# Casting the feed-forward weights in 24 pieces beside the dense attention instead of in three transfers ahead of it

## What was changed

The casts of the three weights are cut in 24 pieces: 8 for each weight, of three of the 22 row groups (the eighth has one). Two pieces are issued in each query block from 0 to 11, once 6 of the block's 16 product steps are done. In blocks 8 to 11 GpSimd scales a piece of the output weight ahead of the two casts. The pieces keep the layout of the source and the partition as the outer axis, where the whole transfers had partition and group merged. What waited for 48 on the semaphore of the casts now waits for 16 x 24.

```diff
@@ sync @@
         e.wait_ge(sem("PV5"), 256)
-        e.wait_ge(sem("wbf"), 48)
+        e.wait_ge(sem("wbf"), 16 * 24)
         for tt in range(4):
             load_x2(1, tt)
@@ gpsimd @@
         e.wait_ge(sem("gkvb"), 16)
-        for dst, src in ((wg_bf, w_gate), (wu_bf, w_up)):
-            e.dma_start(out=dst.rearrange("p j c f -> (p j) (c f)"), in_=src.rearrange("p j c f -> (p j) (c f)")).then_inc(sem("wbf"), 16)
-        e.dma_start(out=wd_bf.rearrange("p j f -> (p j) f"), in_=w_down.rearrange("p j f -> (p j) f")).then_inc(sem("wbf"), 16)
+
+        def casts(q):
+
+            if q >= 12:
+                return
+            e.wait_ge(sem("PV5"), 16 * q + 6)
+            for piece in (2 * q, 2 * q + 1):
+                js = slice(3 * (piece % 8), min(3 * (piece % 8) + 3, 22))
+                if piece < 16:
+                    dst, src = ((wg_bf, w_gate), (wu_bf, w_up))[piece // 8]
+                    e.dma_start(out=dst[:, js, :, :], in_=src[:, js, :, :]).then_inc(sem("wbf"), 16)
+                else:
+                    e.dma_start(out=wd_bf[:, js, :], in_=w_down[:, js, :]).then_inc(sem("wbf"), 16)
+
+        for q in range(8):
+            casts(q)
         e.wait_ge(sem("mkv"), 6)
         e.dma_start(out=wmq, in_=w_mq).then_inc(sem("wm"), 16)
         e.dma_start(out=wmo, in_=w_mo).then_inc(sem("wm"), 16)
@@
             e.tensor_scalar(out=wo[:, c, :], in0=wof, scalar1=gc[:, 5 + c:6 + c], scalar2=None, op0=ALU.mult).then_inc(sem("wog"), 1)
-
-        e.wait_ge(sem("wbf"), 48)
+            casts(8 + c)
+
+        e.wait_ge(sem("wbf"), 16 * 24)
```

## The computation

```python
D_MODEL = 1024; BATCH = 8; SEQ = 4096; D_FF = 2816
B_HEADS = 4; B_NOPE = 128; B_ROPE = 64; B_V = 128
def dense_attention(q, k, v, scale):
    def block(start):
        qb = lax.dynamic_slice_in_dim(q, start, Q_BLOCK, axis=1)
        s = jnp.einsum('bqhd,bkhd->bhqk', qb, k).astype(jnp.float32) * scale
        p = jax.nn.softmax(s, axis=-1).astype(v.dtype)
        return jnp.einsum('bhqk,bkhd->bqhd', p, v)
...
        mixed = jnp.concatenate([rms_norm(o_a, gout_a[l]), rms_norm(o_b, gout_b[l])], axis=-1)
        x = x + mixed @ w_out[l]
...
        hf = rms_norm(x, norm_ffn[l])
        x = x + (jax.nn.silu(hf @ w_gate[l]) * (hf @ w_up[l])) @ w_down[l]
    return rms_norm(x, norm_final)
```

## Baseline

| quantity | value |
|---|---|
| time, median of 3 runs | 2679.9 us (2632.04 to 2863.08) |
| time of the profiled execution | 2628.64 us |
| its span on the slowest core (core 4) | 2626.9 us |
| spans of cores 0, 1, 4, 5 | 2622.6, 2622.8, 2626.9, 2618.3 us (clock 0.975 to 0.977) |
| spans of cores 2, 3, 6, 7 | 2605.6, 2614.2, 2598.5, 2613.2 us (clock 0.984 to 0.989) |
| TensorE matmul busy | 2499.4 us (95%) |
| VectorE, ScalarE, GpSimd busy | 1517.0, 1392.0, 353.8 us |
| chain that ended last | PE 77%, issue 8%, DVE 6%, ACT 6%, DMA 1% |

### Its profile

How to read it: one execution, slowest core, us unless ns; L and a number is a source line. 1 busy time by engine, 2 the same in 40 slices (tenths; PEclk the granted TensorE clock), 3 DMA queues, 4 the chain that set the end, 5 groups by cost and what they waited for, 6 DMA issues and landing times.

```text
span 2626.9 us, 48810 instructions; the slowest of 8 cores (2598.5 to 2626.9 us)
## 1 busy us (share of the span) xinstructions
PE 2499.4 (95%) x16696; PEld 1212.5 (46%) x16696; DVE 1517.0 (58%) x1862; ACT 1392.0 (53%) x1811; POOL 353.8 (13%) x390
## 2 busy tenths in 40 slices
PE   5999999999989998999986999999999999999998
PEld 2444444444544454555533444444444444444444
DVE  6666555555877886988963534444454434444433
ACT  3455557776877795988964332333333233333321
POOL 1000011110000000225530211202021111202120
PEclk9999999999998899999997999999999999999999
DMA  9644256546994001020014424334242433424241
GB/s 202 200 138 149 86 130 132 96 84 177 112 113 70 6 9 37 22 82 14 26 37 156 125 77 140 109 109 120 74 148 72 151 99 113 121 78 129 74 138 64
DMA packets 148054, 263.78 MB, mean 100 GB/s; under 512 B 60128, under 2 KB 101088, under 8 KB 145248
## 3 DMA queue, kind: packets, MB, share of 16 engines
q0 software_dynamic: 37552, 120.09, 20.7%
q1 hardware_dynamic: 110272, 140.59, 18.6%
HBM read 240.18 MB, written 65.54 MB: 116 GB/s over the span
## 4 chain that ended last, share of the span: by engine, by line
PE 77%; issue 8%; DVE 6%; ACT 6%; DMA 1%; POOL 1%; DVEq 0%; SPq 0%; ACTq 0%; POOLq 0%
PE psum L1002 12%; PE psum L978 11%; PE psum L987 10%; PE psum L609 7%; PE psum L886 4%; PE psum L756 4%; ACT arena L1178 3%; PE psum L634 3%; DVE arena L1521 2%; PE psum L909 2%; PE psum L660 2%; PE psum L954 2%; PE psum L721 2%; PE psum L725 2%; PE psum L639 2%
## 5 line engine op out<-in xcount | busy, mean ns | idle before, releaser
L1178 ACT ACTIVATE arena<-psum 128x1024 bf16<-128x1024 f32 x512 | 521.6, 1024 | 78.0 <-PE psum L730 53.1
L1521 DVE TENSOR_TENSOR arena<-arena 128x1024 f32<-128x1024 f32 x416 | 479.8, 1220 | 60.1 <-ACT arena L1178 56.9
L756 PE MATMUL psum<-arena 64*128 64x512 bf16 x2016 | 414.2, 389 | 3.9 <-issue 3.9
L1276 ACT ACTIVATE arena<-psum 128x512 f32<-128x512 f32 x176 | 105.0, 596 | 461.7 <-PE psum L978 461.6
L978 PE MATMUL psum<-arena 128*128 128x512 bf16 x1408 | 334.3, 380 | 1.2 <-ACT arena L1259 1.2
L987 PE MATMUL psum<-arena 128*128 128x512 bf16 x1408 | 332.9, 379 | 0.0
L1002 PE MATMUL psum<-arena 128*128 128x512 bf16 x1408 | 315.6, 379 | 0.0
L1613 DVE SCALAR_TENSOR_TENSOR arena<-arena,psum 128x512 f32<-128x512 f32 x176 | 121.0, 687 | 325.1 <-ACT arena L1276 323.5
L609 PE MATMUL psum<-arena 128*128 128x512 bf16 x960 | 218.9, 386 | 6.6 <-DMA arena<-w_in 3.3
L1097 ACT ACTIVATE arena<-psum 128x896 bf16<-128x896 f32 (+2 forms) x192 | 177.6, 930 | 69.8 <-PE psum L639 69.6
L1198 ACT ACTIVATE arena<-arena 128x1024 bf16<-128x1024 f32 x96 | 101.0, 1052 | 213.0 <-DVE arena L1597 118.0
(11 more groups left out here) (159 smaller groups left out, 3549.6 us busy)
## 6 DMA issues: line engine op xcount, KB each, us to landing
arena<-wg_bf POOLq DMA_DIRECT2D x176, 256.0 KB, 3.0
arena<-wu_bf POOLq DMA_DIRECT2D x176, 256.0 KB, 3.0
arena<-x SPq DMA_DIRECT2D x64, 512.0 KB, 6.4
out<-arena SPq DMA_DIRECT2D x32, 512.0 KB, 2.9
lat_d<-arena SPq DMA_DIRECT2D x8, 1024.0 KB, 5.8
wg_bf<-w_gate POOLq DMA_DIRECT2D x1, 5632.0 KB, 57.1
wu_bf<-w_up POOLq DMA_DIRECT2D x1, 5632.0 KB, 110.1
wd_bf<-w_down POOLq DMA_DIRECT2D x1, 5632.0 KB, 155.4
```

What stands on the lines that cost most here:

```text
L756: ins = e.matmul(out=ps[6 + i], lhsT=vtok[rows, kt, i * 128:(i + 1) * 128], rhs=PT5[G % 3][rows, t, i * 512:(i + 1) * 512], start=(kt == 0 ...
L1178: e.activation(out=PT5[G % 3][:, kt % 2, :], in_=psum[:, SLOT_OF[q, kt] % 3 * 1024:SLOT_OF[q, kt] % 3 * 1024 + 1024], func=AF.Exp, scale=S ...
L1521: e.tensor_tensor(out=own, in0=own, in1=P_, op=ALU.add).then_inc(sem("ad"), 1)
```

## Measured

New time over old: 0.9878, so faster.

With the casts in 24 pieces the kernel takes 2603.7 us (median of 4 runs, lowest 2600.56) against 2632.04 us for the lowest of before; the ratio of the undisturbed runs is 0.9878, with a 95% interval of 0.9848 to 0.9909. So the kernel is 1.2% faster, about 32 us. (The medians of before are higher than its lowest time, since some runs of both kernels fell in a slower state of the chip; they are left out of the ratio.)

What follows compares the result with a forecast made beforehand. TensorE was taken to set the pace in the dense attention. From 2632 us, 4 us for waits and 12 for the clock, 16 in all, gave 2616 us, 8 times in 10 between 2594 and 2650.

Steps and rivals of the forecast that it cites:

- The waits follow the full DMA engines: Dense attention: TensorE's waits last as long as the casts fill the DMA engines; spreading them gains 4 us.
- the 13 us of waits in two blocks: Two blocks under the casts take 91.5 us, 13 more than undisturbed; most should come back in small parts.
- Spreading: Query blocks 0 to 11: about 13 us of DMA work offered in each of 12 blocks instead of 155 us at once.
- The clock: Next three blocks, 19 us longer at granted clock 0.81 after the casts' load; the slowest core gains 12 us.
- The rival, three low-clock stretches instead of one, 2670 us: Twelve blocks: each burst makes waits and lowers the clock, three stretches of 19 us, 2632 + 38; no separate chance given.
- Nothing added at the end: The last piece is issued in block 11, 157 us before the weights are read, so the end gains no time.

## Afterwards

### Why the prediction was nearly right, and which step failed

The main cause of the gain: before, TensorE's instructions came late behind the long DMA packets of the casts, and after the change they come in time. The three whole transfers went in packets of 33 KB that each held a DMA engine for 4.7 us, for 155 us without a break. In that time TensorE stood still again and again, for up to 4.4 us and often about 14 us apart, at fixed places of its program, with nothing that it waited for in the trace. The trace has the DMA packets that bring its instructions, 256 in each: all 68 such gaps of 0.6 us or more, in two profiles of the kernel before and on eight cores, end 0.7 to 1.7 us behind the end of one. A second profile of the kernel before, with the clock up, loses 17.0 us by them on the average core, 4.4 in the block where the casts start and 12.6 in the next six. The gaps of 0.6 us or more make 10.9 of it; the rest, smaller gaps and what follows on a stop, was not read apart. The pieces of the change go in packets of 6 KB and 0.5 us, in bursts of about 9 us, and the gaps are gone.

The proof that full DMA engines are not enough: with the same small pieces all issued at once the DMA engines were 98 to 100% busy for some 150 us as before, yet TensorE's blocks were as fast as undisturbed ones (234.9 us over six blocks, against 247.5 with whole transfers), and the kernel took 2601 to 2608 us against 2619 to 2624. They do delay the instructions, by less. With no casts running a packet of instructions lands when TensorE has 198 instructions left to start (the median), with the engines full of 6 KB packets 64, with 22.5 KB packets 26 to 30, and with 33 KB packets 15 and 3 in the two profiles; 59 of 132 packets there land with 3 or fewer left. What holds a packet of instructions back, its place in an engine's line or something else, is not on record; the packet itself took 0.9 to 2.3 us with the casts and without, so it is late in starting and not slow.

Point by point:

- **Size and sign.** Forecast 2616 us (a gain of 16), measured 2603.7 (a gain of 32 by the ratio 0.988). The sign was right and the size half; that the time lies in the range of 2594 to 2650 us owes more to the width of the range than to the mechanism. The place was right: the gain lies in the first query blocks, where core 4 took 267.7 us over six blocks and takes 235.9 now. Behind them, 400 us to the last mark both times.
- **The waits follow the full DMA engines: this step failed.** The forecast took the 13 us of waits in two blocks for a price of the engine's busy time, paid again in any order, and gave 4 us of gain. None of it is paid any more. With the engines just as full, but of short packets, TensorE lost nothing. The forecast had not looked at how long a single packet is: 4.7 us against 0.5, from one line of the DMA queue view. By an undisturbed block of the same half (38.6 us, not the 39.3 of the second half that the forecast took) the two blocks held 91.5 - 77.1 = 14.3 us.
- **Spreading helps too, but by another way than forecast.** Whole transfers, with packets of 33 KB, lost 17.0 us at once and 3.9 in three stretches of about 50 us; in pieces of 256 rows, with packets of 33 KB too, they lost nothing in bursts of 9 to 13 us. Packets of 22.5 KB lost 5.2 to 5.7 us at once, under 1 us in six stretches of 20 to 28 us and nothing in bursts of 8 to 13. With whole transfers started apart, the first gap came 13 to 52 us after a stretch began. This fits the count of instructions left: undisturbed, TensorE has 198 when the next block of them lands, 9 us of work at 21 in a microsecond, so in a short stretch few blocks come late enough to stop it. It was not tested apart. In the change both helps are there, and either alone is enough at the sizes tried (packets of 6 KB in one stretch of 150 us, or packets of up to 33 KB in bursts of up to 13 us).
- **The clock.** The forecast counted 12 of the 19 us that core 4 lost at a granted clock of 0.81 for 160 us, and took the fall for what follows the casts' load. It began at 730 us on cores 0 and 1 and at 771 on cores 4 and 5, while the casts still ran (until 818 us on core 4):

```profile
780.00:820.00 40.00, 40.00 (x289) 19.27 (x286) 30.78 (x27) 31.12 (x31) 0.00 (x0) 0.81 0.91 130
```

After the change no core showed it, so the term was worth up to 19. A second profile of the kernel before had the gaps without the 0.81, and ended at 2623 us, so the gaps do not need it. That the change is what keeps the low clock away is likely but not shown: a mean clock of 0.972 to 0.977 on two or four cores, which 160 us at 0.81 give, stands in 5 of the 18 undisturbed runs of the kernel before and in none of the 22 of the kernel after and its seven variants. This is also why the gain was 32 us in the first comparison, whose kernel before had the low clock, and why the kernels without gaps gain about 17 on a later chip (2601 against 2619), which is what the gaps cost. What starts the 0.81 stays open. The forecast called 0.81 a mix of 1.2 and 2.4 GHz; whole windows of four cores stand at 0.81 exactly. The Trainium skill names such a third state in "TensorE: Matmul & The Clock Gate", "Part 1: The HAM clock gate": a peak-current limit at 13/16 of the clock, 81.2%, for a whole die. The level agrees with the trace, the reach does not: cores 0, 1, 4 and 5 fell, two of each die, and the other four did not.
- **The rival, three low-clock stretches instead of one, 2670 us,** did not come: neither the profile after nor those of the seven variants that move the same bytes show a core at 0.81 for such a stretch.
- **Nothing added at the end** held: from the last mark to the end of the span 1264.2 us before (core 4) and 1264.1 after (core 6).

### What to carry to other kernels

When a background copy runs beside a busy TensorE, read the packets of its DMA queue, bytes and time each, and not only the busy share: look for gaps of an engine with the releaser "issue" at even distances, and for the packets of the instruction queue just ahead of their ends. Leave the packets of 4 bytes out of a mean size. A copy whose contiguous runs are kept to 6 KB left TensorE undisturbed even with all DMA engines full, though only just: its instructions came as little as 1.3 us in time. Where the runs must be long, bursts of 9 to 13 us with pauses did as well. And take the undisturbed time of a block from the same half of the program: 38.6 and 39.3 us were not the same.

### What the runs showed of the hardware that was not expected

- A contiguous cast from HBM to HBM is cut in packets of up to 33 KB of output, each of which holds a DMA engine for 4.7 us while all eight cores cast at once. Pieces of 256 rows of 2 KB went in packets of 33 KB (16 rows) too, those of 352 and of 1408 rows in packets of 22.5 KB (11 rows).
- TensorE's instructions come in DMA packets of 256. Undisturbed, 198 are left when the next 256 land; at none left TensorE stands still, and starts again 0.7 to 1.7 us behind the packet's end.
- The bytes per second under full load hardly depended on the packet: 109 to 112 GB/s in 40 us windows of core 4 with 6 KB packets and 106 to 110 with 33 KB. So the short packets cost the copy nothing.
- How fast a packet goes does depend on the load: one of 33 KB took 3.1 us in short bursts and 4.7 with the engines full, one of 22.5 KB 2.2 and 3.3.
